# All projections of a second layer as block products of seven multiplications, with rows kept in memory between phases

### What does this kernel compute?

```python
DIL_GROUPS = ((128, 1), (512, 4), (2048, 16))
...
def dilated_mixer(h, w_in, q_norm, k_norm, positions):
    Bsz, S, _ = h.shape
    nh = len(DIL_GROUPS) * DIL_HEADS
    q, k, v, xq = split_cols(h @ w_in, [nh * DIL_HEAD_DIM] * 3 + [D_XA])
    hs = lambda t: t.reshape(Bsz, S, nh, DIL_HEAD_DIM)
    cos, sin = rope_tables(positions, DIL_HEAD_DIM)
    q = apply_rope(rms_norm(hs(q), q_norm), cos, sin)
    k = apply_rope(rms_norm(hs(k), k_norm), cos, sin)
    v = hs(v)
    outs, lses = [], []
    for g, (window, dilation) in enumerate(DIL_GROUPS):
        sl = slice(g * DIL_HEADS, (g + 1) * DIL_HEADS)
        o, lse = dilated_window_attention(q[:, :, sl], k[:, :, sl], v[:, :, sl], window, dilation)
        outs.append(o)
        lses.append(lse)
    ...
```

### Which lines change?

One phase now makes the projections of all three groups ahead of the three attentions. It goes through six parts of 768 columns, each as a product of two by two blocks in seven multiplications (512 tokens by 512 channels by 384 columns), from sums of blocks of the tokens, made once, and of the weights, made for each part by VectorE. ScalarE makes the high parts of the operands, VectorE the low ones and the additions behind the products. Rows of 384 columns pass through a ring of seven slots: squares on ScalarE, both products of the rotation on VectorE, their sum on GpSimd, the scale on ScalarE, and a store to memory. The attentions load the rows back in the order of their group and turn queries and keys themselves. The gains are folded into the tables of the rotation.

```diff
+B11, B12, B21, B22 = range(4)
+R11, SUM2, SUM4, SUM3, R22, R12, R21 = range(7)
+BLOCK, ROPED = 384, 256
+RING = 7
+SQUARED_IN = {2: (0, 1), 3: (2, 3), 5: (4, 5, 6), 6: (7, 8, 9), 7: (10, 11, 12), 8: (13, 14, 15)}
+SCALED_IN = {p + 1: quads for p, quads in SQUARED_IN.items()}
...
+def rows_phase(nc, ph, psum, neg_half, hT_hi, hT_lo, h_room, sum_hi, sum_lo, sum_room, rooms, raws, begun, xq_gain, gains, w, order, tables_d, rows_d, xq_d, stored,
...
+        slot_room = sb("slots", [P, 3, BLOCK])
...
+        A11, A12, A21, A22 = tokens_of(0, 0), tokens_of(1, 0), tokens_of(0, 1), tokens_of(1, 1)
+        S1, S2, S3, S4 = range(4)
+        lefts = [A11, A12, sum_of(S2), sum_of(S1), sum_of(S3), sum_of(S4), A22]
+        W11, W21, T2, T1, T3, W22, T4 = range(7)
...
+        def slot(k):
+            s = k % RING
+            return slot_room[:, s, :] if s < 3 else raws.tiles[(s - 3) // 2][:, (s - 3) % 2 * BLOCK:((s - 3) % 2 + 1) * BLOCK]
+        def wait_slot(eng, k):
+            if k >= RING:
+                eng.wait_ge(stored[k % RING], 16 * (k // RING))
...
+        def weight_parts(c, which):
+            kh, e = which // 2, which % 2
+            off, b = order[c // 2] * D_DIL, 2 * (c % 2) + e
+            cols = len(order) * D_DIL
+            roped_cols = w[:, c % 2 * cols + off + e * ROPED:c % 2 * cols + off + (e + 1) * ROPED]
+            value_cols = w[:, 2 * cols + off + b * P:2 * cols + off + (b + 1) * P]
+            return half_rows(roped_cols, kh), half_rows(value_cols, kh)
...
+            def store(c, q):
+                k, t, b = tile(c, q), token_tile_of(q), 2 * (c % 2) + half_of(q)
+                sp.wait_ge(scaled, k - TT + 1)
+                sp.dma_start(rows_d[c // 2][t * P:(t + 1) * P, b * BLOCK:(b + 1) * BLOCK], slot(k)).then_inc(stored[k % RING], 16)
...
+            for m in range(LASTM + 3):
+                c, j = divmod(m, 7)
+                if c < CH and j >= 3:
+                    which, last_use = {3: (B11, T1), 4: (B12, T3), 5: (B22, W22), 6: (B21, T4)}[j]
+                    sp.wait_ge(op_split, 7 * c + last_use + 1)
+                    if c + 1 < CH:
+                        load(c + 1, which)
+                    else:
+                        load_rows((B11, B12, B22, B21).index(which))
+                for c, q in due(SCALED_IN, m):
+                    store(c, q)
...
+            def square_rows(c, q):
+                act.wait_ge(mixed, entered(c, q))
+                s, i = place_in(c, q)
+                act.wait_ge(rooted, root_number(c, q) - 3)
+                square(tile(c, q), 2, P, sums[:, s, 2 * i:2 * i + 2])
+            def scale(c, q):
+                k, (s, i) = tile(c, q), place_in(c, q)
+                act.wait_ge(rooted, root_number(c, q) + 1)
+                act.wait_ge(roped, k - TT + 1)
+                for h in range(2):
+                    cols = slice(h * P, (h + 1) * P)
+                    ins = nc.scalar.activation(slot(k)[:, cols], slot(k)[:, cols], ACT.Copy, scale=rstd[:, s, 2 * i + h:2 * i + h + 1])
+                ins.then_inc(scaled, 1)
+            def high(o):
+                c, j = divmod(o, 7)
+                hi, lo, raw_sum = operands[o % 2]
+                if j in (W11, W21, W22):
+                    which = {W11: B11, W21: B21, W22: B22}[j]
+                    act.wait_ge(w_loaded[which], 32 * (c + 1))
+                    raw = rooms[which]
+                else:
+                    act.wait_ge(t_made, 4 * c + {T1: 1, T2: 2, T4: 3, T3: 4}[j])
+                    raw = raw_sum if j == T2 else rooms[{T1: B11, T3: B12, T4: B21}[j]]
+                if o == 1:
+                    act.wait_ge(xq_done, TT - begun.TILES)
+                if o >= 2:
+                    act.wait_ge(p_done, 4 * (o - 1))
+                nc.scalar.activation(hi, raw, ACT.Copy).then_inc(op_high, 1)
...
+            for m in range(LASTM + 3):
+                c, j = divmod(m, 7)
+                if m == 0:
+                    enter_xq(7)
+                if c < CH and j == 1:
+                    copy_first(c)
+                if m + 1 < LASTM:
+                    high(m + 1)
+                if m == 0:
+                    high_sum(S1, 3)
+                    square_xq(6)
+                    square_xq(7)
+                if m == 1:
+                    high_sum(S2, 5)
+                if m == 4:
+                    high_sum(S4, 8)
+                for cq in due(SQUARED_IN, m):
+                    square_rows(*cq)
+                for cq in due(SCALED_IN, m):
+                    scale(*cq)
...
+            def make(c, i):
+                if i == T1:
+                    dve.wait_ge(w_loaded[B12], 32 * (c + 1))
+                    ins = nc.vector.tensor_tensor(rooms[B11], rooms[B12], rooms[B11], ALU.subtract)
+                elif i == T2:
+                    dve.wait_ge(w_loaded[B22], 32 * (c + 1))
+                    dve.wait_ge(t_made, 4 * c + 1)
+                    dve.wait_ge(p_done, product(c, 0))
+                    ins = nc.vector.tensor_tensor(operands[(7 * c + T2) % 2][2], rooms[B22], rooms[B11], ALU.subtract)
+                elif i == T4:
+                    dve.wait_ge(t_made, 4 * c + 2)
+                    ins = nc.vector.tensor_tensor(rooms[B21], rooms[B21], operands[(7 * c + T2) % 2][2], ALU.subtract)
+                else:
+                    ins = nc.vector.tensor_tensor(rooms[B12], rooms[B22], rooms[B12], ALU.subtract)
+                ins.then_inc(t_made, 1)
+            def low(o):
+                c, j = divmod(o, 7)
+                hi, lo, raw_sum = operands[o % 2]
+                dve.wait_ge(op_high, o + 1)
+                raw = raw_sum if j == T2 else rooms[{W11: B11, W21: B21, T1: B11, T3: B12, W22: B22, T4: B21}[j]]
+                nc.vector.tensor_tensor(lo, raw, f32(hi), ALU.subtract).then_inc(op_split, 1)
+            sources = {R11: (W21, first_kept, None), SUM2: (T2, first_kept, second_kept), SUM4: (T1, second_kept, first_kept),
+                       SUM3: (T3, second_kept, second_kept), R22: (T3, first_kept, None), R12: (W22, first_kept, None), R21: (T4, second_kept, None)}
+            needs = {SUM4: SUM2, SUM3: SUM4, R22: SUM4, R12: SUM4, R21: SUM3}
+            def put(c, which):
+                j, x, kept = sources[which]
+                for i in range(4):
+                    dve.wait_ge(p_done, product(c, j) - 3 + i)
+                    if which in needs:
+                        dve.wait_ge(mixed, mix(c, needs[which], i))
+                    else:
+                        dve.wait_ge(copied, copy(c, i))
+                    out = kept[i] if kept else slot(tile(c, 4 * (R11, R22, R12, R21).index(which) + i))
+                    if kept is None:
+                        wait_slot(dve, tile(c, 4 * (R11, R22, R12, R21).index(which) + i))
+                    nc.vector.tensor_tensor(out, x[i], bank(7 * c + j, i), ALU.add).then_inc(mixed, 1)
+            def cross_rows(c, q):
+                k, t = tile(c, q), token_tile_of(q)
+                dve.wait_ge(mixed, entered(c, q))
+                if k - TT >= 2:
+                    dve.wait_ge(roped, k - TT - 1)
+                if q == 0 and c < 2:
+                    dve.wait_ge(tabled, 2 * c + 2)
+                x = slot(k)[:, 0:ROPED].rearrange("p (h two k) -> p h two k", two=2, k=P // 2)
+                y = cross[(k - TT) % 2].rearrange("p (h two k) -> p h two k", two=2, k=P // 2)
+                s = sin_of[c % 2](t).rearrange("p (two k) -> p two k", two=2)
+                for two in range(2):
+                    ins = nc.vector.tensor_tensor(y[:, :, two, :], x[:, :, 1 - two, :], s[:, 1 - two, :].unsqueeze(1).broadcast_to([P, 2, P // 2]), ALU.mult)
+                ins.then_inc(crossed, 1)
+            def turn(c, q):
+                k, t = tile(c, q), token_tile_of(q)
+                dve.wait_ge(crossed, k - TT + 1)
+                dve.wait_ge(squared, k + 1)
+                if q == 0 and c < 2:
+                    dve.wait_ge(tabled, 2 * c + 1)
+                rows = slot(k)[:, 0:ROPED].rearrange("p (h n) -> p h n", n=P)
+                nc.vector.tensor_tensor(rows, rows, cos_of[c % 2](t).unsqueeze(1).broadcast_to([P, 2, P]), ALU.mult).then_inc(turned, 1)
...
+            for m in range(LASTM + 2):
+                c, j = divmod(m, 7)
+                if c < CH and j >= 2:
+                    for which in {2: (R11,), 3: (SUM2,), 4: (SUM4,), 5: (SUM3, R22), 6: (R12,)}[j]:
+                        put(c, which)
+                if c and j == 0:
+                    put(c - 1, R21)
+                if c < CH and j == 0:
+                    make(c, T1)
+                if c < CH and j == 1:
+                    make(c, T2)
+                    make(c, T4)
+                if c < CH and j == 3:
+                    make(c, T3)
+                if m + 1 < LASTM:
+                    low(m + 1)
...
+                for cq in due(SQUARED_IN, m):
+                    cross_rows(*cq)
+                    turn(*cq)
...
```

(197 more changed lines are left out.)

320 lines of the change are left out of this document (284 added, 36 removed).

### What did one profiled run look like?

The page is one execution under the profiler, slowest core; times in us unless marked ns, Lnnn a source line. Parts: engine busy times, 40 slices in busy tenths (PEclk is TensorE's granted clock), DMA queues, the critical chain, the costliest instruction groups (busy, mean ns, idle before and its releaser), DMA issues. The chain is left out here.

```text
span 2438.3 us, 31873 instructions
## 1 busy us (share of the span) xinstructions
PE 2383.5 (98%) x11700; PEld 2021.3 (83%) x11700; DVE 1709.8 (70%) x2782; ACT 1020.6 (42%) x2078; POOL 201.3 (8%) x269
## 2 busy tenths in 40 slices
PE   8999999999999999999999999999999999999998
PEld 7998877888888888878788889888888888888877
DVE  4432574489999989896553462463779999998996
ACT  6433553344444444436334442333344444444443
POOL 2010021000000000002212121112100000000000
PEclk9999999999999999999999999999999999999999
DMA  4331122222222248843102111202722222227863
GB/s 154 92 92 22 37 85 67 81 80 78 84 90 87 78 136 303 272 131 139 53 18 83 36 35 48 63 30 75 219 89 83 82 78 85 88 87 258 293 190 127
DMA packets 207666, 257.69 MB, mean 106 GB/s; under 512 B 38504, under 2 KB 141912, under 8 KB 207512
## 3 DMA queue, kind: packets, MB, share of 16 engines
q1 hardware_dynamic: 203352, 255.65, 31.9%
q10 hardware_dynamic: 4160, 0.02, 0.1%
HBM read 206.54 MB, written 49.09 MB: 105 GB/s over the span
## 5 line engine op out<-in xcount | busy, mean ns | idle before, releaser
L52 PE MATMUL psum<-f_T_lo 128*128 128x512 f32 x616 | 241.6, 392 | 1.4 <-DVE f_T_lo L690 0.8
L53 PE MATMUL psum<-f_T_lo 128*128 128x512 f32 x616 | 239.8, 389 | 0.0
L54 PE MATMUL psum<-f_T_lo 128*128 128x512 f32 x616 | 239.8, 389 | 0.0
L52 PE MATMUL psum<-w_hi,hT_hi 128*128 128x512 f32 x576 | 229.3, 398 | 4.2 <-DVE w_lo L1476 2.1
L54 PE MATMUL psum<-w_hi,hT_lo 128*128 128x512 f32 x576 | 226.4, 393 | 0.0
L53 PE MATMUL psum<-w_lo,hT_hi 128*128 128x512 f32 x576 | 226.1, 393 | 0.0
L52 PEld LDWEIGHTS psum<-w_hi,hT_hi 128*128 128x128 f32 x576 | 124.8, 217 | 22.3 <-issue 3.9
L52 PEld LDWEIGHTS psum<-f_T_lo 128*128 128x128 f32 x616 | 115.6, 188 | 30.5 <-DVE f_T_lo L690 7.1
L54 PEld LDWEIGHTS psum<-w_hi,hT_lo 128*128 128x128 f32 x576 | 125.0, 217 | 18.0
L53 PEld LDWEIGHTS psum<-w_lo,hT_hi 128*128 128x128 f32 x576 | 125.1, 217 | 16.6
L52 PE MATMUL psum<-hT_hi,f_up_hi 128*128 128x512 f32 x352 | 137.4, 390 | 0.4 <-DVE f_up_lo L629 0.4
(11 more groups left out here) (432 smaller groups left out, 5919.2 us busy)
## 6 DMA issues: line engine op xcount, KB each, us to landing
raw<-in_ffn_w_up_dram SPq DMA_DIRECT2D x88, 512.0 KB, 4.7
activations<-f_act SPq DMA_DIRECT2D x44, 512.0 KB, 2.6
w_raw<-in_b_w_in_dram SPq DMA_DIRECT2D x18, 1024.0 KB, 5.7
f_up_pieces<-activations SPq DMA_DIRECT2D x30, 512.0 KB, 4.4
f_up_pieces<-in_ffn_w_down_dram SPq DMA_DIRECT2D x22, 512.0 KB, 4.8
x_between<-XY SPq DMA_DIRECT2D x16, 512.0 KB, 5.0
XY<-x_between SPq DMA_DIRECT2D x16, 512.0 KB, 6.8
w_raw<-in_a_w_in_dram SPq DMA_DIRECT2D x8, 768.0 KB, 5.6
```

The lines of the kernel that those rows point to most:

```text
L52: nc.tensor.matmul(out, lhs_hi, rhs_hi, start=start, stop=False)
L53: nc.tensor.matmul(out, lhs_hi, rhs_lo, start=False, stop=False)
L54: return nc.tensor.matmul(out, lhs_lo, rhs_hi, start=False, stop=stop)
```

### What were the times without the change?

| what | us |
|---|---|
| median of three runs | 2442.65 (2440.76 to 2444.62) |
| the profiled execution, its own time | 2440.05 |
| its span | 2438.3 |
| TensorE matmul busy | 2383.5 (98%) |
| VectorE busy | 1709.8 (70%) |
| ScalarE busy | 1020.6 (42%) |
| GpSimd busy | 201.3 (8%) |

### What was predicted before the run?

TensorE was taken to bound the projections; 62 us saved against 70 us of new costs made the kernel 8 us slower, 2450 us, with 2415 to 2480 in 8 of 10 cases.

### Faster or slower?

Run time went up by 2.6%.

The kernel takes 2504.35 us (2502.84 to 2507.26, four runs) against 2441.7 us measured beside it: 1.0258 times as long, 95% interval 1.0240 to 1.0276. It is slower by about 63 us. The profiled execution has a span of 2501.6 us, also 63.3 us more than before.

What follows compares the result with a forecast made beforehand.

Steps and rivals of the forecast that it cites:

- 62 us saved: Projections: 43 us from narrower matmuls, 16 us from turns that leave and perhaps 3 us from phase beginnings, together 62 us.
- 70 us of new costs: Attentions and long phase: 18 us turns, 20 store stall, 9 end, 6 beginning, 17 slots; together 70 us.
- Matmuls of 384 columns start 0.173 us apart, so 43 us go.: Projections: 1728 matmuls of 512 columns become 2016 of 384, so 392 us become 349.
- With turns and phase beginnings, 62 us leave the projections.: Projections: besides 43 us of matmuls, about 200 turns give 16 us and two of three phase beginnings perhaps 3 us.
- The beginning costs 6 us.: Start of the one long projection phase: token sums must be made there, 6 us.
- The turns cost about 6 us in each attention, 18 us.: Three attentions: the turns now lie where TensorE and ScalarE have little room, about 6 us in each, 18 us.
- The first attention stands some 20 us for a store behind 11 MB of loads.: First attention: some 11 MB of loads queue ahead of its first store, 30 us at 360 GB/s, 20 counted as stall.
- The ring of seven slots costs 17 us.: Six projection parts: last rows of each wait for stores of earlier scaled rows, about 3 us a part, 17 us.
- The end of the long phase costs 9 us.: End of the projection phase: additions, rotation and scale drain before an attention can begin, 9 us.

### Why was the prediction wrong?

The prediction said 8 us slower, as the net of 62 us saved and 70 us of new costs, with a chance of 0.50 for slower. The change is 63 us slower. The direction was right, the size far off: the time lies outside of the range. **The main cause is that the projection phase kept only 5 us of the 84 us that its matmuls and turns gave up, and that the attentions became 65 us longer (from 125 to 190 us), because moved and new work now lies where TensorE waits for it.** Four of these waits were taken away one by one: with the turns one token tile earlier the kernel took 17.2 us less, with the loads of the second group's rows behind the stores 9.2, with GpSimd's work at the beginning of the phase cut to eight columns 27.9, and with ScalarE's scale ahead of its squares 12.3. All four together gave 68.8 us, more than the 63 us that were lost, but the third of them leaves out work that the result needs.

- *Matmuls of 384 columns start 0.173 us apart, so 43 us go.* Right: in the phase they start 0.1733 us apart.
- *With turns and phase beginnings, 62 us leave the projections.* Too small. The projections had taken 445.0 us; the new phase without any stall would be 361 us (11.6 for the last queries of the cross attention, 2016 times 0.1733), which is 84 us less. What the old phases lost beyond full matmuls was underrated by 22 us: their 1728 wide matmuls took 404.6 us from start to start, and not 392, and their 218 turns, with the gaps at them, 26 us, and not 16. That went in favour of the change.
- *The beginning costs 6 us.* One of the two steps that failed most. The first of the six parts took 93.0 us, 35 more than the 58.2 without a stall and some 30 more than the others. Only the making of the token sums was counted there, not that GpSimd was given long instructions right beside VectorE's. With GpSimd's instructions of the beginning cut to eight columns, and VectorE's left as they were, the part took 66.6 us and the kernel 27.9 us less. The trace shows how: VectorE's instruction of 2048 columns with two inputs in SBUF takes 2.29 us, or 4.43 beside a running instruction of GpSimd. The Trainium skill, "SBUF — State Buffer", section "SBUF: two separate sides", says that a VectorE instruction with two SBUF inputs and a GpSimd instruction that reads SBUF take turns at one pair of ports, each for a whole instruction. By that rule an instruction waits for the rest of the other's, and the trace agrees: four instructions of 64 columns took 5.22 us beside one of GpSimd of 4.62 us, and 0.87 otherwise.
- *The turns cost about 6 us in each attention, 18 us.* The other step that failed most: with the wait for the store gone (the second group's loads behind the stores), the three attentions still took 54 us more than before. Only work was priced. A token tile turned its keys just ahead of the scores that need them, so VectorE's copy lay open in each tile. The second and third attention, in which no wait for a store stands out, grew by 17.4 and 15.2 us; with the turns one tile earlier they grew by 10 each, and the kernel took 17.2 us less. With both changes some 34 us of growth are left in the three attentions. The turns' own work on TensorE is 7.0 us in each by estimate (sixteen turns of four blocks, 0.44 us from start to start); the cause of the rest stays open.
- *The first attention stands some 20 us for a store behind 11 MB of loads.* The mechanism was right, the size half: ScalarE waited 10.0 us once, and the kernel took 9.2 us less with the second group's loads put behind the stores. The loads came at 379 to 435 GB/s where the prediction took 360, and the slower attention needed the store later: with the turns one token tile earlier the wait for it was 13.4 us.
- *The ring of seven slots costs 17 us.* The mechanism was right and the term too small: the last five parts took 63.1 to 64.1 us against 58.2 without a stall, 27 us in all. TensorE's wait itself was 3.5 to 3.8 us in each of the five, 18 us, near what was forecast. The other 9 us, which were not in the sum, lie mostly just behind it: the next product took up to 9.8 us in place of 8.3 at a granted clock of 0.83, or, where the clock stayed at 1.00, was followed by a second gap of 0.8 us. An earlier scale, the one thing changed, gave 12.3 us back.
- *The end of the long phase costs 9 us.* It took 17.4: rows that wait for a slot, then twice a root on GpSimd (1.4 us) with a scale and a store behind it. Before the change TensorE stood about 1.1 us at the end of each projection phase. No run isolated this term.

Summed up: 84 us saved, 35 lost in the first part (93.0 against 58.2), 27 in the other five, 17 at the end, 65 in the attentions and 3 elsewhere give 63 us. What the four experiments leave open is what remains in the attentions (about 10 us in the second and third, 14.5 in the first), the remaining 3 to 4 us of a part and the 17 at the end; these were read from the traces and not isolated.

### What carries over to other kernels?

A saving on the engine that bounds a stage is only worth what its neighbours let through: list for every moved piece of work not only what engine does it, but which instruction waits for it directly, and put it one step earlier in its engine's queue. Long instructions of GpSimd beside VectorE's instructions with two SBUF operands are not free work; shift them to a stretch where VectorE has room (here they were only shortened, not shifted). Issue bulk loads for a later stage behind the stores that the present one waits for.

### What did the runs show of the hardware?

- VectorE and GpSimd stretched each other: 128 by 2048 with both inputs in SBUF took 2.29 us alone and 4.43 us beside GpSimd, and GpSimd's four columns took 0.24 us or 3.76. VectorE's additions with one input in PSUM were not stretched: two of 384 columns took 1.01 us beside a GpSimd instruction of 4.57 us, and 1.01 us where GpSimd's work was cut to eight columns.
- The loads of the first attention ran at up to 435 GB/s into SBUF, above the highest slice in the same attention before (398).
- After TensorE had stood for 17.2 us at the end of the phase, its granted clock was 0.50 (the level of 1.2 GHz) from 1580 to 1600 us, and again from 1620 to 1630 after the 7.7 us of the store; a turn of four blocks took 1.06 us there and 0.60 at full clock. So a stall cost more than its own length.
- Shorter waits did not always cost clock. Behind TensorE's waits of 3.5 to 3.8 us in the last five parts the granted clock over the next ten us or so was 0.83 three times and 1.00 twice; with the turns one tile earlier, which left this phase as it was, it was 0.71 to 0.73 in the three parts looked at. A product of 48 matmuls took 8.3 us at 1.00, 9.8 at 0.83 and 10.8 to 10.9 at 0.71 to 0.73.
